# Down projection of the last MLP: where the seven-product squares stand, when the accumulators are added, and in which order the outputs are read

**Profiler page.** The page is one execution under the profiler, slowest core; times in us unless marked ns, Lnnn a source line. Parts: engine busy times, 40 slices in busy tenths (PEclk is TensorE's granted clock), DMA queues, the critical chain, the costliest instruction groups (busy, mean ns, idle before and its releaser), DMA issues.

```text
span 2342.4 us, 33882 instructions
## 1 busy us (share of the span) xinstructions
PE 2282.4 (97%) x12378; PEld 1951.4 (83%) x12378; DVE 1661.7 (71%) x2020; ACT 1223.5 (52%) x1649; POOL 122.4 (5%) x98
## 2 busy tenths in 40 slices
PE   9999999999999999999999999999999998998996
PEld 8888888887898888888888888888777877877875
DVE  8778777867686556888555556687786785786677
ACT  6447744587744455575444444445544544543543
POOL 0004012000021000000000000030000000000000
PEclk9999999999999999999999999999999999999999
DMA  7455555455456554557556555555544554554553
GB/s 257 164 180 178 182 174 197 160 172 185 157 176 201 187 184 168 189 183 250 196 192 195 192 192 189 165 207 170 184 176 162 198 188 152 191 187 157 185 198 108
DMA packets 117524, 428.99 MB, mean 183 GB/s; under 512 B 13391, under 2 KB 13671, under 8 KB 116888
## 3 DMA queue, kind: packets, MB, share of 16 engines
q1 hardware_dynamic: 114048, 415.29, 52.4%
q0 software_dynamic: 2688, 11.62, 1.4%
q10 hardware_dynamic: 664, 0.36, 0.1%
HBM read 425.04 MB, written 2.18 MB: 182 GB/s over the span
## 4 chain that ended last, share of the span: by engine, by line
PE 66%; issue 28%; DVE 3%; ACT 1%; DMA 1%; POOL 0%; SPq 0%; DVEq 0%; ACTq 0%; POOLq 0%
PE GP L524 26%; PE GP L550 19%; PE GP L533 14%; PE PT L754 1%; PE LOG L774 1%; PE GP L481 1%; PE OP L792 1%; PE GP L482 1%; PE GP L483 1%; DVE WL L1463 1%; PE GP L694 1%; ACT TH L1407 0%; ACT WH L1040 0%; DVE TL L2036 0%; PE GP L703 0%
## 5 line engine op out<-in xcount | busy, mean ns | idle before, releaser
L1463 DVE TENSOR_TENSOR WL<-RAW,WH 128x1024 fp32r<-128x1024 f32 x760 | 936.8, 1258 | 363.2 <-ACT WH L1040 359.7
L1040 ACT ACTIVATE WH<-RAW 128x1024 fp32r<-128x1024 f32 x760 | 787.3, 1055 | 545.4 <-PE GP L550 201.0
L524 PE MATMUL GP<-H,WH 128*128 128x512 f32 x3168 | 753.5, 394 | 13.7 <-DVE XT L2061 13.2
L524 PEld LDWEIGHTS GP<-H,WH 128*128 128x128 f32 x3168 | 592.0, 190 | 138.2 <-issue 16.9
L533 PE MATMUL GP<-H,WL 128*128 128x256 f32 x3168 | 401.9, 284 | 0.0
L533 PEld LDWEIGHTS GP<-H,WL 128*128 128x128 f32 x3168 | 393.4, 191 | 9.0 <-issue 1.3
L550 PE MATMUL GP<-WH,H 128*128 128x512 f32 x896 | 222.3, 390 | 0.0
L550 PEld LDWEIGHTS GP<-WH,H 128*128 128x128 f32 x896 | 167.6, 188 | 34.5
L1494 DVE TENSOR_TENSOR S<-GP,LO 128x512 f32<-128x512 f32 (+1 forms) x97 | 66.9, 690 | 128.5 <-ACT LO L1064 128.3
L1064 ACT ACTIVATE LO<-GP 128x512 f32<-128x512 f32 x99 | 58.9, 595 | 171.5 <-PE GP L533 170.3
L524 PE MATMUL GP<-G,WH 128*128 128x512 f32 x576 | 134.7, 390 | 0.0
(11 more groups left out here) (335 smaller groups left out, 2337.6 us busy)
## 6 DMA issues: line engine op xcount, KB each, us to landing
RAW<-w_dram SPq DMA_DIRECT2D x784, 512.0 KB, 4.4
B<-bias_rows POOLq DMA_DIRECT2D x14, 512.0 KB, 6.3
GATE_B<-gates_dram POOLq DMA_DIRECT2D x3, 1024.0 KB, 11.5
X<-x_dram SPq DMA_DIRECT2D x4, 512.0 KB, 8.0
y_dram<-Y SPq DMA_DIRECT2D x4, 512.0 KB, 3.1
GAIN<-final_dram POOLq DMA_DIRECT2D x1, 1024.0 KB, 6.8
ONEHOT<-onehot_dram ACTq DMA_DIRECT2D x1, 148.5 KB
small<-small_dram ACTq DMA_DIRECT2D x1, 90.0 KB, 9.5
```

The costliest lines, as they stand in the source:

```text
L524: mm = pe.matmul(ps[:, n], wh[:, k, n * P:(n + 1) * P], R2[:, k0 + order[4 * j + k]], start=(j == 0 and k == 0), stop=False, skip_group_ch ...
L1040: act.activation(WH[:, slot], RAW[:, full], ACT.Copy).then_inc(hi_ready, 1)
L1463: dve.tensor_tensor(WL[:, low], RAW[:, low], WH[:, sub.base % AHEAD].bitcast(F32), ALU.subtract)\
```

**Starting point.**

- median of 3 runs: 2335.09 us (2334.51 to 2337.81)
- the profiled execution's own time: 2344.24 us
- its span: 2342.4 us
- PE busy: 2282.4 us, 97% of the span
- DVE busy: 1661.7 us, 71%
- ACT busy: 1223.5 us, 52%
- weights moved: mean 183 GB/s
- mean granted TensorE clock: 0.987 of full speed

**Task.**

```python
h = rms_norm_2(x, norm_mlp_g[l])
x = x + jnp.square(jax.nn.relu(h @ w_mlp_up[l])) @ w_mlp_down[l]    # 2048 -> 8192 -> 2048
...
return rms_norm_2(x, final_g)
```

**Patch.** Three things change in the down pairs. The squares of k are taken in their natural order, with seven products in the third, fourth and sixth (k = 2, 3 and 5; the weights in memory are ordered to match). `take_sums` now stands behind the splits of the pair's last position, and its four SBUF additions are a function of their own, `add_sums`, right behind it. And the low halves of the next stage's first four subs, which DVE made ahead of `take_output`, are now made two by two, behind the outputs of h = 0 and behind those of h = 1. With these go a later wait of PE in `by_output` (for the low halves only ahead of the first low product) and a later wait of DVE for the last norm's gain (behind the sums of the seventh pair, not ahead of the pair).

```diff
-DOWN_ORDER = (0, 1, 2, 3, 4, 6, 5, 7)
-SEVEN = (2, 4, 6)
+SEVEN = (2, 3, 5)
 SEVENS = len(SEVEN)
-SUMS_READ = DOWN_ORDER.index(SEVEN[-1])
+SUMS_READ, SUMS_ADDED = 7, 7
...
@@ by_output (PE)
                 pe.wait_ge(hi_ready, s + 2 * n)
-                pe.wait_ge(lo_ready, s + 2 * n)
...
+                        if h == c == 0:
+                            pe.wait_ge(lo_ready, s + 2 * n)
                         for b, (_, wl) in zip(bs, both):
...
@@ down_pair (ACT)
-                for at, b in enumerate(DOWN_ORDER):
-                    if at == SUMS_READ + 2:
+                for b in range(2, 8):
+                    if b in SEVEN:
+                        seven_splits(SEVENS * (2 * g + side) + SEVEN.index(b))
+                    else:
+                        splits(2)
+                    if b == SUMS_READ:
                         act.wait_ge(t_used, SEVENS * (2 * g + side + 1))
                         act.activation(E1, rest[0], ACT.Copy).then_inc(e1_ready, 1)
-                    if b in SEVEN:
-                        seven_splits(SEVENS * (2 * g + side) + SEVEN.index(b))
-                    elif at >= 2:
-                        splits(2)
...
@@ take_sums (DVE)
                 dve.sem_inc(acc_taken, 1)
+
+            def add_sums(n):
+
+                x = [[quarter(n % 2, h, c) for c in range(2)] for h in range(2)]
                 dve.tensor_tensor(x[0][0], x[0][0], E1, ALU.add)
...
@@ down_pair (DVE)
-                for at, b in enumerate(DOWN_ORDER):
-                    if at == SUMS_READ + 2:
-                        take_sums(n, acc)
+                for b in range(2, 8):
                     if b in SEVEN:
                         m = SEVENS * n + SEVEN.index(b)
                         weight_sums(m)
                         seven_splits(m)
-                    elif at >= 2:
+                    else:
                         splits(2)
+                    if b == SUMS_READ:
+                        take_sums(n, acc)
+                    if b == SUMS_ADDED:
+                        add_sums(n)
                 used.add(16)
                 blk.add(2)
-                if g < 3 or side == 0:
-                    splits(4)
                 return keep
...
                             take_output(2 * g + side, keep, h, 0)
                             take_output(2 * g + side, keep, h, 1).then_inc(psum_free, 1)
+                            splits(2)
...
-            dve.wait_ge(gain_last, 16)
             for side in range(2):
                 keep = down_pair(3, side)
+                if side == 0:
+                    dve.wait_ge(gain_last, 16)
                 for h in range(2):
...
                     if side:
                         last_norm(h)
+                    else:
+                        splits(2)
```

More of the change, by code:

```diff
@@ L666, in down_pair @@
                     pe.wait_ge(xt_taken, 8)
-                for at, b in enumerate(DOWN_ORDER[:len(DOWN_ORDER) - ends]):
+                for b in range(8 - ends):
                     if side == 0:
@@ L672, in down_pair @@
                     else:
-                        eight_products(b, keep, start=(at == 0))
+                        eight_products(b, keep, start=(b == 0))
                 if side == 0:
                     pe.wait_ge(gl_ready, 28 + 8 * g + 7)
-                by_output(DOWN_ORDER[len(DOWN_ORDER) - ends:], keep)
+                by_output(range(8 - ends, 8), keep)
                 blk.add(2)
@@ L2270, in quarters @@
                      np.concatenate([w[:, 1, :, :, 0], w[:, 0, :, :, 1]], axis=-1)])
-    return subs.transpose(3, 1, 0, 2, 4)[:, list(DOWN_ORDER)].reshape(-1, P, SUB)
+    return subs.transpose(3, 1, 0, 2, 4).reshape(-1, P, SUB)
 def weight_stream(a):
```

**Effect.** Change in run time: -2.5%.

The changed kernel takes 2279.89 us (median of 4 executions, 2278.77 to 2280.38) against 2336.45 us of the kernel before (4 executions, 2334.51 to 2342.95): a ratio of 0.9752, with a 95% interval of 0.9732 to 0.9773. That is 56.6 us less. Forecast were 2272 us, 2266 to 2284, so the time lies in the range, and the gain is 6.6 us smaller than the forecast's 63.2.

The account below looks back on a forecast made before the run. PE, busy for 97% of the span, was taken as the bound. Its closed holes summed to 25.3 + 21.5 + 8.0 + 8.4 = 63.2 us, which from the median of 2335.1 gave 2272 us, range 2266 to 2284.

Parts of the forecast that it names:

- The holes: PE's six holes of 2.57 us before `by_output` and three of 4.58 before up blocks close, gaining 25.3 and 21.5 us.
- the slow clock: PE at half clock behind each hole in the first three groups: 6 x 1.64 + 3 x 2.57 = 17.6 us.
- The pair's schedule: Each undisturbed down pair takes PE 41.5 us; DVE starts the next side's weight sums at 4.0 us.
- The cover of 1.4 us at position 3: In a down pair, `TH` is ready at 15.6 us and PE wants it at 17.0.
- Rival B: Squares at neighbouring positions 2 and 3 make PE wait about 1.1 us in seven pairs: 2280 to 2287, chance 0.13.
- Side 0: Seventh pair falls from 49.5 to 41.5 us as hole, late `TH` and slow clock go: 8.0 us gained.
- Side 1: Last pair, where DVE's chain decides: last output starts at 46.8 us after the pair's start, not 55.2, gaining 8.4.
- The places of the squares: In the down pairs, squares at neighbouring positions 2 and 3 cost nothing, hidden behind PE with 1.4 us of cover.
- C: Sums run late behind `by_output`, so up stages still wait for outputs: 21 us back, 2293, chance 0.06.
- D: Weight loads in the down pairs cannot be sustained and become the bound: about 2335 us, chance 0.02.
- E: DVE's turn of its list exceeds the pair's 41.5 us; slower, 2352 at 10 us over, chance 0.02.
- the restart holes: PE's three waits for outputs before the next up block, 4.58 us plus 2.57 of slow clock each: 21.5 us.

Follow-up runs that it names:

- lows_ahead: Changed kernel with DVE making the next stage's four low halves ahead of the outputs again: 2303.8 us.
- sums_first: Changed kernel with the sums read and added ahead of the last position's splits again, PE's later wait kept: 2295.53 us.
- dve_plus2: Changed kernel with two more DVE operations (128x1024 sums, results unused) in each pair, behind the square at position 2: 2290.26 us.
- gain_wait: Changed kernel with DVE's wait for the gain back ahead of the seventh pair: 2284.87 us.
- old_places: Changed kernel with the squares back at positions 2, 4 and 5, sums and outputs as changed: 2280.29 us.
- lo_wait: Changed kernel with PE's wait for the low halves back ahead of the last position's first matmul: 2281.09 us.
- the second trace: Trace of another execution of the kernel before, run again with no edit; its 12 executions have a median of 2336.64 us.

**Why the prediction was right, point by point.**

- **The holes.** Right in place, size and cause. Taking back the order of low halves and outputs brings back the three holes of 4.4 us and none ahead of `by_output` (`lows_ahead`); taking back the place of the sums brings back a hole ahead of every `by_output` (`sums_first`), a us shorter than before the change. Taken back one at a time, the five parts cost 23.9 + 15.6 + 5.0 + 1.2 + 0.4 = 46 of the 56.6 us. The rest is open; it fits what the place of the sums and PE's later wait do together, as an estimate 1.0 us in each of seven pairs and the slow clock behind the longer holes.
- **The pair's schedule.** Forecast 41.5 us from start to start, measured 41.48; DVE's first weight sum forecast at 4.0 us into side 1, measured 1710.82 - 1706.99 = 3.8. The cover of 1.4 us at position 3 was measured at 1.2 to 1.5 (`dve_plus2`). Rival B (waits for `TH` in most pairs) was that much DVE time away, and with 2.5 us more on DVE it is what happens (`dve_plus2`, seven waits). Whether the neighbours or DVE's full list would then be to blame is not shown.
- **Group 3.** Side 0: 8.0 us were forecast and came, 49.51 to 41.51 us. Side 1: first weight sum forecast at 6.7, measured 2229.42 - 2222.59 = 6.8; PE's waits 1.2 and 0.5, measured 1.2 and 0.3; last output forecast at 46.8, measured 2269.35 - 2222.59 = 46.8. The gain's wait was priced as part of the 8.0 us; taken back alone it costs 3.1 in the trace and 5.0 by the medians (`gain_wait`).
- **The places of the squares** were put at nothing, and are, with the rest changed (`old_places`). PE's later wait is covered in seven pairs as long as the sums stand late, and then is worth 1 us in all (`lo_wait`).
- **Rivals C, D and E** did not occur. PE waits for no output and for no load in the down pairs, the weights come at 203 GB/s, and DVE's turn of the list fits into 41.5 us with 1.8 to spare.
- **The term that was mis-sized** is the slow clock: 17.6 us behind nine holes, and some more within the two sums of group 3, read from one execution and subtracted from a median of others. That execution had a granted clock of 0.987, the typical one 0.990 to 0.991, and it took 7.8 us more than the median of 2336.45. The part that was too large is the 6 x 1.64 us behind the `by_output` holes: the second trace has slow clock behind two of the six only, and four of them missing make, as an estimate from these two traces, 4 x 1.64 = 6.6 us, the size of the shortfall. The 3 x 2.57 us behind the restart holes stand in both traces. From profiled execution to profiled execution the spans fell by 2342.4 - 2277.7 = 64.7 us, for 63.2 summed; in the new one the first pair has no slow start (1.6 us in the old one), which about accounts for the surplus.

**What to carry to other kernels.**

When an engine's hand-written list ends a stage, put what the next stage needs first ahead of what is merely ready to be made, and look for an item that waits on something raised only at the very end: here two low halves held four outputs, and these a whole stage, three times over (23.9 us when put back). Before subtracting a sum taken from one profiled execution from a median, compare its granted clock and its own time with those of the others; here most idle times were the same in both traces, and the slow clock behind the short ones was not. Nor are parts of a change worth what each one shows alone: two of them here close the same hole. And once the waits are gone, measure the slack of the next engine by adding work to it: here 1.3 us of it in each pair cost 2 us in all, and 2.5 us cost 10.

**What the runs showed of the hardware.**

- The same idle time of PE, 2.41 us at the same place of the program, was followed by half clock in one execution (0.82 over the hole and the `by_output` behind it) and by none in another (1.00). Over 29 executions the time goes with the mean granted clock, from 2333.74 us at 0.992 to 2343.82 us at 0.987; where the slow clock lies was seen in the two traces only. Holes of 1.41 us (`sums_first`) were followed by next to none, and those of 4.42 us by about 2.6 us in each of six cases. The changed kernel, with one hole of 3.4 us left, spreads over 1.6 us in four executions, and its first pair takes from 41.6 to 44.5 us in its variants with that same hole.
- A POOL product of 128x512 beside DVE operations with two SBUF operands slows these by about half (2.36 us for two to 3.43 and 3.82), nearly all that moving it off DVE gave; the DVE operation with a PSUM operand stayed at 0.69 us.
